# Inverse of the DeltaNet triangular matrices: packed diagonal 64x64 blocks for its two lower doubling levels

**Trace summary.** One profiled execution on the slowest core, in us unless ns is written; L12 is line 12 of the kernel. 1 busy time (PEld: TensorE's weight loads), 2 busy tenths in 40 slices (PEclk: granted clock), 3 DMA queues, 4 the chain that ended last, 5 costly groups with the idle time before them and its releaser, 6 DMA issues.

```text
span 3372.1 us, 50038 instructions
## 1 busy us (share of the span) xinstructions
PE 3216.7 (95%) x17956; PEld 2998.1 (89%) x17956; DVE 2492.9 (74%) x4217; ACT 1346.5 (40%) x2398; POOL 277.0 (8%) x373
## 2 busy tenths in 40 slices
PE   7999898989999999899999999999999999899997
PEld 7899898979999998868999998899999898888997
DVE  7888976667887885567887887788788886666444
ACT  2333556243334334354334333433433365533332
POOL 1000004510000000000000000000000000640000
PEclk9999999999999999999999999999999999999999
DMA  7555310044544553214553554355445431013331
GB/s 292 218 198 211 142 71 1 26 163 187 205 181 187 218 205 136 102 41 185 204 219 142 207 218 160 147 198 216 181 187 208 160 129 52 26 48 134 120 122 75
DMA packets 66032, 515.99 MB, mean 153 GB/s; under 512 B 8144, under 2 KB 16336, under 8 KB 18048
## 3 DMA queue, kind: packets, MB, share of 16 engines
q1 hardware_dynamic: 60512, 493.12, 38.0%
q0 software_dynamic: 5408, 21.37, 1.7%
HBM read 509.65 MB, written 4.82 MB: 153 GB/s over the span
## 4 chain that ended last, share of the span: by engine, by line
PE 87%; DVE 7%; ACT 2%; issue 1%; DMA 1%; SPq 0%; POOL 0%; DVEq 0%; POOLq 0%; ACTq 0%
PE bank L1774 76%; PE bank L1964 5%; DVE xhat L1359 1%; DMA mod_raw<-mod_w 1%; DVE x L1363 1%; PE bank L1970 1%; PE bank L2072 1%; DVE split_lo L1209 1%; PE bank L1915 1%; DVE mod_junk L434 1%; PE bank L1822 0%; DVE xS_lo L1302 0%; PE bank L1826 0%; DVE blocks L1478 0%; PE bank L1823 0%
## 5 line engine op out<-in xcount | busy, mean ns | idle before, releaser
L1774 PE MATMUL bank<-xS_hi,split_hi 128*128 128x386 f32 (+2 forms) x3280 | 1120.2, 342 | 13.5 <-DVE gate_n L1325 10.2
L1774 PE MATMUL bank<-xS_hi,split_lo 128*128 128x386 f32 (+2 forms) x3280 | 1111.0, 339 | 0.0
L1774 PE MATMUL bank<-xS_lo,split_hi 128*128 128x386 f32 (+2 forms) x3280 | 1109.8, 338 | 0.0
L1209 DVE TENSOR_TENSOR split_lo<-raw,split_hi 128x1024 fp32r<-128x1024 f32 x644 | 778.7, 1217 | 263.2 <-ACT split_hi L835 263.2
L835 ACT ACTIVATE split_hi<-raw 128x1024 fp32r<-128x1024 f32 x644 | 652.6, 1051 | 490.0 <-DMA raw<-ffn_w 347.8
L434 DVE SCALAR_TENSOR_TENSOR mod_junk<-mod_raw,cond 128x1024 f32<-128x1024 f32 x536 | 655.7, 1223 | 62.7 <-DVE mod_junk L434 36.1
L1774 PEld LDWEIGHTS bank<-xS_hi,split_hi 128*128 128x128 f32 (+1 forms) x3280 | 617.4, 188 | 28.8 <-DVE split_lo L1209 10.6
L1774 PEld LDWEIGHTS bank<-xS_lo,split_hi 128*128 128x128 f32 (+1 forms) x3280 | 618.5, 189 | 9.9 <-issue 0.4
L1774 PEld LDWEIGHTS bank<-xS_hi,split_lo 128*128 128x128 f32 (+1 forms) x3280 | 618.6, 189 | 1.0
L1774 PE MATMUL bank<-split_hi,hid_hi 128*128 128x512 f32 x1056 | 413.2, 391 | 1.6 <-DVE hid_lo L1337 1.6
L1774 PE MATMUL bank<-split_lo,hid_hi 128*128 128x512 f32 x1056 | 412.9, 391 | 0.0
(11 more groups left out here) (277 smaller groups left out, 3209.2 us busy)
## 6 DMA issues: line engine op xcount, KB each, us to landing
raw<-ffn_w SPq DMA_DIRECT2D x176, 1536.0 KB, 7.6
mod_raw<-mod_w SPq DMA_DIRECT2D x134, 1024.0 KB, 4.8
raw<-a_in_w SPq DMA_DIRECT2D x20, 1536.0 KB, 6.4
gate_bc<-gate_dram POOLq DMA_DIRECT2D x12, 1024.0 KB, 5.3
raw<-b_in_w SPq DMA_DIRECT2D x8, 1536.0 KB, 6.3
raw<-a_out_w SPq DMA_DIRECT2D x4, 1536.0 KB, 8.1
mod_first<-mod_w SPq DMA_DIRECT2D x5, 1024.0 KB, 21.9
mod_first<-mod_rows SPq DMA_DIRECT2D x5, 1024.0 KB, 23.9
```

The source lines that it names most:

```text
L1209: dve.tensor_tensor(split_lo[:, unit.slot, q, 0:w], raw[:, unit.slot, q, 0:w], f32(split_hi[:, unit.slot, q, 0:w]), ALU.subtract).then_inc ...
L1774: ins = pe.matmul(out, lhsT, rhs, start=start and i == 0, stop=stop and i == 2)
```

**Timings so far.**

| what | value |
|---|---|
| median of 3 runs | 3374.56 us (3374.05 to 3378.11) |
| the profiled execution's own time | 3373.96 us |
| its span in the profile | 3372.1 us |
| TensorE matmul busy | 3216.7 us (95%) |
| VectorE busy | 2492.9 us (74%) |
| ScalarE busy | 1346.5 us (40%) |
| GpSimd busy | 277.0 us (8%) |

**Computes.**

```python
lmat = jnp.where(strict, jnp.einsum('nbhid,nbhjd->nbhij', kb, k) * decay, 0.0)
amat = lmat + jnp.eye(CHUNK, dtype=F32)
rhs = jnp.concatenate([v * beta[..., None], kb * jnp.exp(gcum)[..., None]], axis=-1)
sol = lax.linalg.triangular_solve(amat, rhs, left_side=True, lower=True, unit_diagonal=True)
...
def step(s, xs):
    u_i, w_i, attn_i, qg_i, kd_i, gl_i = xs
    v_new = u_i - jnp.einsum('bhcd,bhde->bhce', w_i, s)
    o = jnp.einsum('bhcd,bhde->bhce', qg_i, s) + jnp.einsum('bhij,bhje->bhie', attn_i, v_new)
    s = s * gl_i[..., None, None] + jnp.einsum('bhcd,bhce->bhde', kd_i, v_new)
    return s, o
```

**Change tried.** Levels 4 and 5 no longer touch whole 128x128 matrices. The two diagonal 64x64 blocks of each C, B and Y are stored packed: partitions 0 to 63 hold the first block and partitions 64 to 127 the second, with 64 columns for each head, so that a group is 128x256 elements. A product of four full 128x128 matmuls becomes eight 64x64 matmuls (`diagonal`), which use rows and columns 0 to 63 of the array and rows and columns 64 to 127 in turn; the transposes between levels are done the same way. The elementwise steps (spreading the blocks, masks, subtractions, copies out of PSUM) run on 128x256 elements. The full solved matrix `W_S` is put together at levels 5 and 6 from the halves, for two groups of each wave with one VectorE instruction more, and for the other two with one ScalarE copy more; four GpSimd memsets in wave 0 zero its unused quarter. GpSimd now starts to spread the next wave's C after the level-6 z products, where it had waited for the level-6 y products.

```diff
...
@@ -289,7 +290,12 @@
     amap = place("amap", [P, MAPS, P], at=region_raw)
     wk_at = [region_w + (32 + 2 * i) * KB for i in range(8)] + [region_r + (48 + 2 * i) * KB for i in range(3)] + [region_m + 13 * KB]
     wk = [place(f"wk{i}", [P, GROUP, P], at=at) for i, at in enumerate(wk_at)]
+    W_S = wk[0:4]
+    packed = lambda slots: [wk[s][:].rearrange("p (u h) c -> p u (h c)", u=2)[:, u].rearrange("p (h c) -> p h c", h=GROUP)
+                            for s in slots for u in range(2)]
+    P_C, P_B = packed((4, 5)), packed((6, 7))
     W_Y = wk[8:12]
+    P_Y = packed((8, 9, 10, 11))[::2]
     decay_ring = wk[8:11]
     lb = place("lb", [P, 4, 33 * BLK], at=region_w + 32 * KB)
     bb = place("bb", [P, 4, BLK, BLK], at=region_w + 32 * KB + 4 * 33 * BLK * 4)
...
@@ -515,8 +515,8 @@
         d, quad = divmod(j, 2)
         i = map_at(w, d, quad)
         part, m = (0, i) if i < 32 else (1, i - 16)
-        src = compact[:, part, :, m:m + GROUP].rearrange("p i (h o) -> p h o i", o=1).to_broadcast([P, GROUP, P // BLK, BLK])
-        mask = block_mask.rearrange("p (o b i) -> p o b i", o=1, i=BLK).to_broadcast([P, GROUP, P // BLK, BLK])
+        src = compact[:, part, :, m:m + GROUP].rearrange("p i (h o) -> p h o i", o=1).to_broadcast([P, GROUP, HALF // BLK, BLK])
+        mask = block_mask.rearrange("p (o b i) -> p o b i", o=1, i=BLK).to_broadcast([P, GROUP, HALF // BLK, BLK])
         return eng.tensor_tensor(tile.rearrange("p h (b i) -> p h b i", i=BLK), src, mask, ALU.mult)
 
     def tail_index(layer):
@@ -730,7 +730,11 @@
 
             pool.wait_ge(cc_ready, a + 1)
             for j in range(4):
-                expanded(pool, W_B[0][j], bc, j, 0, block_mask).then_inc(w_pool[j], 1)
+                expanded(pool, P_B[j], bc, j, 0, block_mask).then_inc(w_pool[j], 1)
+            pool.wait_ge(w_pool[3], event("pool", 3, a, 0, "be"))
+            for j in range(4):
+                rows_of, cols_of = (SECOND, FIRST) if j < 2 else (FIRST, SECOND)
+                steps.settle(pool.memset(W_S[j][rows_of, :, cols_of], 0.0))
 
             for e, (c, quad) in enumerate(MAP_ORDER):
                 pool.wait_ge(kq_copied, N_MAP * a + e + 1)
@@ -745,12 +749,10 @@
                 pool.tensor_tensor(dst, dn_v[:, c, heads_of(quad)], small(SM_BETA, c, d, quad), ALU.mult).then_inc(w_pool[j], 1)
 
             def spread_next(w):
-                for j in range(4):
-                    mm(j, w, "y6")
-                    expanded(pool, W_C[w + 1][j], cc, j, w + 1, block_mask).then_inc(w_pool[j], 1)
-                for j in range(4):
-                    mm(j, w, "z6")
-                    expanded(pool, W_B[w + 1][j], bc, j, w + 1, block_mask).then_inc(w_pool[j], 1)
+                for compact, tiles in ((cc, P_C), (bc, P_B)):
+                    for j in range(4):
+                        mm(j, w, "z6")
+                        expanded(pool, tiles[j], compact, j, w + 1, block_mask).then_inc(w_pool[j], 1)
 
             for j in range(4):
                 mm(j, 0, "z6")
@@ -1047,10 +1049,19 @@
                 def mm(j, name):
                     act.wait_ge(w_mm[j], event("mm", j, a, w, name))
 
-                for lev in LEVELS[:-1]:
-                    for j in range(4):
-                        mm(j, f"t{lev}")
-                        act.activation(W_B[w][j].rearrange("p h c -> p (h c)"), ps[4 + j][:], ACT.Copy).then_inc(w_act[j], 1)
+                def turned_half(j, rows_of):
+                    return ps[4 + j][rows_of, 0:GROUP * HALF].rearrange("p (h c) -> p h c", h=GROUP)
+
+                for j in range(4):
+                    mm(j, "t4")
+                    act.activation(P_B[j], turned_half(j, slice(0, P)), ACT.Copy).then_inc(w_act[j], 1)
+                for j in range(4):
+                    mm(j, "t5")
+                    if j < 2:
+                        act.activation(P_B[j][FIRST], turned_half(j, FIRST), ACT.Copy).then_inc(w_act[j], 1)
+                    else:
+                        act.activation(W_S[j][FIRST, :, FIRST], turned_half(j, FIRST), ACT.Copy)
+                        act.activation(W_S[j][SECOND, :, SECOND], turned_half(j, SECOND), ACT.Copy).then_inc(w_act[j], 1)
                 for j in range(4 if w else 0):
                     d, quad = divmod(j, 2)
                     mm(j, "qs")
@@ -1499,7 +1510,7 @@
             dve.wait_ge(cc_ready, a + 1)
             dve.wait_ge(mask_copied, a + 1)
             for j in range(4):
-                expanded(dve, W_C[0][j], cc, j, 0, ps[7][:, 0:P]).then_inc(w_dve[j], 1)
+                expanded(dve, P_C[j], cc, j, 0, ps[7][:, 0:HALF]).then_inc(w_dve[j], 1)
 
             def squares_summed(n):
 
@@ -1520,20 +1531,28 @@
                 def mm(j, name):
                     dve.wait_ge(w_mm[j], event("mm", j, a, w, name))
 
+                def half_bank(i, rows_of=slice(0, P)):
+                    return ps[i][rows_of, 0:GROUP * HALF].rearrange("p (h c) -> p h c", h=GROUP)
+
                 for lev in LEVELS:
                     for j in range(4):
                         mm(j, f"y{lev}")
                         if lev == LEVELS[-1]:
-                            ins = dve.tensor_copy(W_Y[j][FIRST, :, SECOND], bank(j)[FIRST, :, SECOND])
+                            ins = dve.tensor_copy(P_Y[j][FIRST], half_bank(j, FIRST))
                         else:
-                            ins = dve.tensor_tensor(W_Y[j][:], bank(j), per_head(level_mask[lev - LEVELS[0]]), ALU.mult)
+                            ins = dve.tensor_tensor(P_Y[j], half_bank(j), per_head(level_mask[lev - LEVELS[0]]), ALU.mult)
                         ins.then_inc(w_dve[j], 1)
                     for j in range(4):
                         mm(j, f"z{lev}")
-                        keep, of = W_C[w][j], bank(4 + j)
                         if lev == LEVELS[-1]:
-                            keep, of = (W_B[w][j][SECOND, :, FIRST], of[SECOND, :, FIRST]) if j >= 2 else (keep[FIRST, :, SECOND], of[FIRST, :, SECOND])
-                        dve.tensor_tensor(keep, keep, of, ALU.subtract).then_inc(w_dve[j], 1)
+                            rows_of, cols_of = (FIRST, SECOND) if j < 2 else (SECOND, FIRST)
+                            ins = dve.tensor_scalar(W_S[j][rows_of, :, cols_of], half_bank(4 + j, rows_of), -1.0, None, ALU.mult)
+                        elif lev == LEVELS[1] and j < 2:
+                            dve.tensor_tensor(W_S[j][SECOND, :, SECOND], P_C[j][SECOND], half_bank(4 + j, SECOND), ALU.subtract)
+                            ins = dve.tensor_tensor(W_S[j][FIRST, :, FIRST], P_C[j][FIRST], half_bank(4 + j, FIRST), ALU.subtract)
+                        else:
+                            ins = dve.tensor_tensor(P_C[j], P_C[j], half_bank(4 + j), ALU.subtract)
+                        ins.then_inc(w_dve[j], 1)
                     if w == 2 and lev == LEVELS[1]:
                         dve.wait_ge(c0_sq, a + 1)
                         dve.tensor_reduce(sumsq[:, 0:HEADS], first_sq, AX.X, ALU.add).then_inc(o_sum, 1)
...
@@ -1964,10 +1983,16 @@
                     ins = pe.matmul(ps[bank][:, h * P:(h + 1) * P], lhsT(h), rhs(h), start=True, stop=True)
                 return ins
 
-            def quarter(bank, rows_of, cols_of, lhsT, rhs):
+            def quarter(bank, rows_of, lhsT, rhs):
                 for h in range(GROUP):
-                    out_of = ps[bank][rows_of, h * P + cols_of.start:h * P + cols_of.stop]
+                    out_of = ps[bank][rows_of, h * HALF:(h + 1) * HALF]
                     ins = pe.matmul(out_of, lhsT(h), rhs(h), start=True, stop=True)
+                return ins
+
+            def diagonal(bank, lhsT, rhs, halves_of=(FIRST, SECOND)):
+                for h in range(GROUP):
+                    for half in halves_of:
+                        ins = pe.matmul(ps[bank][half, h * HALF:(h + 1) * HALF], lhsT(half, h), rhs(half, h), start=True, stop=True)
                 return ins
 
             def key_map(e):
...
@@ -2042,9 +2067,10 @@
                         if w == 2 or d == 0:
                             dv(j, "o", w - 1)
                     if lev == LEVELS[-1]:
-                        quarter(j, FIRST, SECOND, lambda h: amap[SECOND, i + h, FIRST], lambda h: W_C[w][j][SECOND, h, SECOND]).then_inc(w_mm[j], 1)
+                        of = (lambda h: W_S[j][SECOND, h, SECOND]) if j < 2 else (lambda h: P_C[j][SECOND, h])
+                        quarter(j, FIRST, lambda h: amap[SECOND, i + h, FIRST], of).then_inc(w_mm[j], 1)
                     else:
-                        four(j, lambda h: amap[:, i + h], lambda h: W_C[w][j][:, h]).then_inc(w_mm[j], 1)
+                        diagonal(j, lambda half, h: amap[half, i + h, half], lambda half, h: P_C[j][half, h]).then_inc(w_mm[j], 1)
 
                 def z_product(j, lev):
                     dv(j, f"y{lev}")
@@ -2059,24 +2085,27 @@
                         else:
                             dv(j, "st", 1)
                     if lev < LEVELS[-1]:
```

(49 more changed lines are left out.)

**After the run.** New time over old: 0.9897, so faster.

The changed kernel takes 3341.43 us (median of 4 runs, 3335.0 to 3343.97) against 3374.68 us for the kernel before (3374.05 to 3378.11). The ratio is 0.9897, with a 95% interval of 0.9879 to 0.9914: between 29 and 41 us faster. The forecast was 3337 us, with a range of 3324 to 3369 us.

What follows compares the result with a forecast made beforehand. TensorE was taken to bound the inverse's waves. Per layer 5.5 + 7.5 + 7.5 = 20.5 us, for two layers about 40 us, less a little for new waits: 38 us, giving 3337 us, range 3324 to 3369 us.

Steps and rivals of the forecast that it cites:

- the mechanism: In levels 4 and 5 of the inverse, the two corners overlap, taking a phase from 3.57 us to about 1.85 us.
- The step from the attention scores: Four attention-score instructions on two row halves took 0.92 us, not about 1.34 us, so the inverse's corners should overlap too.
- The sum: Savings over the three waves of a layer: 5.5 + 7.5 + 7.5 = 20.5 us, about 40 us for two layers.
- 5.5 us for wave 0: Most that wave 0's value scaling, begun at 589.12 us before, can start earlier, as GpSimd's attention products end near 584 us.
- 7.5 us for each of the other two waves: Saving per wave of the inverse: 7.0 us from phases, about 1.5 us from transposes, about 1 us given back.
- 7.0 us for the phases: Four phases of a wave, y and z at levels 4 and 5, save 1.75 us each.
- 1.5 us for the transposes: The eight group transposes of a wave save about 1.5 us together.
- 1 us for the split subtraction: The split subtraction at level 5 gives back about 1 us of a wave's saving.
- the cap: In wave 0, GpSimd's attention products take 14.82 us behind spreading and four memsets, limiting the gain to about 5.5 us.
- a little: Taken off the two layers' gain of about 40 us for new waits, leaving 38 us.
- The way to the other side: Corners do not overlap and every switch drains the array, adding some 75 us: about 3430 us; slower had chance 0.10.
- The 0.1 us that the prediction put on each switch: Cost of draining the array, 0.1 us more for each of 8 matmuls of 16 products in six waves, some 75 us.

**Why the prediction was right.**

The time came out at 3341 us where 3337 us was forecast, and the mechanism is the one that was forecast. That the sum came so close is in part luck, as some of its terms were too small and others too large (below).

**The main cause: two 64x64 corners of the array work at the same time.** With diagonal blocks in two corners, a phase (one product of all four groups, 64 instructions) passes in 1.87 us, 0.029 us an instruction. In a kernel that leaves out the second block and sends the first through its corner twice, all waits and elementwise steps unchanged, the same 64 take 3.73 us, 0.058 us each, and the kernel takes 3412 us, 1.1% more than the kernel before. The whole-matrix phase that they replace took 3.57 us. So twice the instructions of half the length gain nothing by themselves, and the gain is the overlap. The Trainium skill, TensorE: Matmul & The Clock Gate, section "Part 3: Packing small matmuls — row/col tiling", says that matmuls in different tiles of the array run concurrently; this case's trace agrees, by those two numbers.

**The step from the attention scores held.** The prediction had inferred the overlap from the attention layer of the kernel before, where four instructions on two row halves took 0.92 us instead of the 1.34 us that their columns asked for. That was a hint rather than a proof, as the rows of the array were split there but not its columns. It carried over, and a phase came out at 1.87 us where 1.85 us was forecast.

**The halved elementwise steps gained nothing alone.** With the overlap taken away but these steps halved, wave 1's inverse took 23.7 us, against 22.8 us before the change. TensorE bounded these waves then, so shorter steps on other engines bought nothing. They may be needed for the overlap to pay: VectorE's four halved subtractions of a phase take 1.82 us, which just fits beside TensorE's 1.87 us, while four whole ones at 0.69 us each would take 2.8 us. That is an estimate from the trace of the kernel before, and no run shows it.

**The sum: 20.5 us a layer forecast, 17.9 us measured.** The prediction had counted 5.5 us for wave 0, capped by GpSimd, and 7.5 us for each of the other two waves: 7.0 us for the phases and 1.5 us for the transposes, less 1 us for the split subtraction.

- Wave 0 began its value products 4.97 us earlier where 5.5 us was forecast. GpSimd's queue of attention products had been named as the cap, and it was, with TensorE idle for 6.11 us behind it.
- The inverses of waves 1 and 2 took 8.7 and 8.9 us less on TensorE (layer 0), without waits and gaps, where 7.5 us was forecast. The split subtraction cost nothing: the chain of waits stays on TensorE through levels 4 and 5. The gain of the transposes came about in another way than thought. Those of level 5 saved nothing, 0.44 us a group before and 0.47 us after, since four transpose instructions became sixteen matmul instructions against the identity. At level 6 (wave 0) quarters and transposes together went from 4.8 to 2.8 us, and in the trace their instructions alternate.
- Against that stand new waits, which the prediction had put at about 2 us for both layers (40 us less "a little", 38 us). Waves 1 and 2 each lost about 0.4 us at their start to VectorE's copy of the outputs. Wave 1 lost 1.40 us more in a gap whose cause is open.
- The largest loss the prediction had not thought of: after the idle time TensorE was granted about half its clock (0.56), and the value products took 6.58 us, not 4.12 us. With the idle time filled by matmuls that nothing reads, they took 3.74 us at full clock.

So the stretch from the value products to the end of wave 1's inverse gave 4.45 us (8.7 less 0.4, 1.4 and 2.45 us), and the last wave 8.45 us. Moving 8 of GpSimd's 12 attention products behind the value scaling took wait and slow clock away together, 8.7 us in layer 0, and the kernel then took 3327 us.

**The way to the other side did not come.** The prediction had feared that the corners would not overlap and that each switch would drain the array, for 3430 us. Blocks of eight instructions in one corner and then eight in the other, instead of two and two, cost 0.036 us an instruction and 3350 us in all, so even this order overlaps. The 0.1 us that the prediction put on each switch stands in no row, and the changed kernel, which switches corners after every two instructions, passes 64 of them in 1.87 us altogether. Only with all of it in one corner did the kernel become slower than before, 3412 us. Most of that loss was wave 0 at about half the clock: 42.9 us in place of 25.8 us from the first spreading to the value products in layer 0, and 39.9 us in place of 25.8 us in layer 3.

**What to carry to other kernels.**

Where a block-diagonal matrix is multiplied whole, putting its blocks in separate corners of the array can halve the time of TensorE's products, as here from 3.57 to 1.87 us a phase. Alternating the corners finely was worth more than doing them in blocks (1.87 against 2.30 us), and the engines that empty PSUM must keep up with the shorter phase. A pair of matmuls on two halves of the array that is already in the trace, set against its column count, can hint ahead of time at the overlap: here 0.92 us in place of 1.34 us. When a stage on the critical engine is shortened, look at what the other engines have queued in front of the next thing it needs: work there that nobody needs yet should go behind. A new wait on TensorE can cost more than its length: here the 32 instructions behind a wait of 6.11 us ran at a clock of 0.56 and took 2.5 us longer.

**What the runs showed of the hardware that was not expected.**

- Swapping the order of the loops did not take the overlap away: with blocks of eight instructions for each corner, instructions of one corner and of the next block in the other passed alternately, at 0.036 us each, between 0.029 (alternating by two) and 0.058 us (one corner).
- The two corners overlapped while writing to different partitions of the same PSUM bank. The Trainium skill, TensorEngine Tiling (Array Packing), section "Gotcha 1: PSUM Pressure", says that different row tiles cannot access the same bank simultaneously. The 1.87 us for 64 instructions, half of the 3.73 us in one corner, differ from that, and the measurement decides.
- With all matmuls in one corner TensorE was busy without a break and yet stayed at half the clock through 31 us of wave 0 (0.50), while the two-corner kernel had 1.00 over 16 us from the start of the same wave. A two-corner kernel that began the wave lower, the one with matmuls added in the wait for GpSimd, had 0.79 from 567 to 575 us and 1.00 from 575 to 581 us. In wave 1 the one-corner matmuls ran at 1.00 for 23.8 us, after whole-matrix products. What kept the clock low in wave 0 was not tried and stays open.
- In wave 1 of the changed kernel TensorE's sequencer stood still for 1.40 us in layer 0 and 1.82 us in layer 3 without a releaser in the profile ("issue"), as the load of the state ended. The run with TensorE kept busy in the wait showed no such gap in layer 0 and one of 0.9 us in layer 3. In the changed kernel a packet of the instruction queue (q8, 0.02 MB) passed among the last transfers of the state shortly before either gap (between 604.5 and 605.0 us, and between 2930.5 and 2931.0 us), so instructions that came late are a candidate. That was not tried, and the cause stays open.
